# Weight slots of 1 MB stored as two blocks of 4 KB rows in place of one block of 8 KB rows

**Trace summary.** The page is one execution under the profiler, slowest core; times in us unless marked ns, Lnnn a source line. Parts: engine busy times, 40 slices in busy tenths (PEclk is TensorE's granted clock), DMA queues, the critical chain, the costliest instruction groups (busy, mean ns, idle before and its releaser), DMA issues.

```text
span 801.7 us, 6238 instructions; the slowest of 8 cores (796.7 to 801.7 us)
## 1 busy us (share of the span) xinstructions
PE 587.1 (73%) x2633; PEld 215.1 (27%) x2633; DVE 128.7 (16%) x295; ACT 88.3 (11%) x158; POOL 3.2 (0%) x9
## 2 busy tenths in 40 slices
PE   3999987666667666676788977777666667756666
PEld 2454431111112111111233331313222222312124
DVE  3039410400040022004621000010101000000011
ACT  2002141100010021012121000010101000000012
POOL 1000000000000000000000000000000000000000
PEclk9999999999999999999767878788999998999999
DMA  8999999999999999999999999999999999999992
GB/s 277 346 341 338 339 336 339 338 342 342 342 336 345 336 343 340 340 344 334 340 341 341 337 338 338 337 341 341 336 342 340 338 339 341 331 348 336 343 323 84
DMA packets 38185, 265.63 MB, mean 331 GB/s; under 512 B 4399, under 2 KB 4847, under 8 KB 6157
## 3 DMA queue, kind: packets, MB, share of 16 engines
q1 hardware_dynamic: 37296, 263.73, 96.8%
q10 hardware_dynamic: 861, 1.49, 0.6%
HBM read 264.69 MB, written 0.52 MB: 331 GB/s over the span
## 4 chain that ended last, share of the span: by engine, by line
DMA 77%; PE 19%; DVE 2%; SPq 1%; ACT 0%; issue 0%; DVEq 0%; ACTq 0%
DMA ring<-w_ffn_in 31%; DMA ring<-w_gate 30%; DMA ring<-w_ffn_out 11%; PE psum L714 8%; PE psum L736 7%; DMA ring<-w_o 5%; PE psum L939 2%; DMA x<-x_window 1%; SPq L283 1%; PE psum L891 1%; PE psum L749 0%; DVE stats L482 0%; DVE ht_region L636 0%; DVE x L640 0%; PE psum L723 0%
## 5 line engine op out<-in xcount | busy, mean ns | idle before, releaser
L736 PE MATMUL psum<-ring,cmap_region 128*64 128x512 f32 x704 | 185.3, 660 | 72.5 <-DMA ring<-w_ffn_in 70.3
L736 PE MATMUL psum<-ring,ht_region 128*64 128x512 f32 x576 | 138.9, 603 | 58.5 <-DMA ring<-w_gate 58.3
L939 PE MATMUL psum<-ring,mixers 128*64 128x256 f32 x704 | 96.2, 431 | 31.0 <-ACT mixers L309 18.7
L736 PEld LDWEIGHTS psum<-ring,cmap_region 128*64 128x64 f32 x704 | 49.4, 146 | 202.5 <-DMA ring<-w_ffn_in 100.0
L309 ACT ACTIVATE mixers<-psum 64x512 f32<-64x512 f32 (+3 forms) x66 | 34.6, 528 | 419.3 <-PE psum L736 346.8
L736 PEld LDWEIGHTS psum<-ring,ht_region 128*64 128x64 f32 x576 | 36.8, 136 | 157.2 <-DMA ring<-w_gate 110.1
L939 PEld LDWEIGHTS psum<-ring,mixers 128*64 128x64 f32 x704 | 55.2, 154 | 68.9 <-ACT mixers L309 20.9
L714 PE MATMUL psum<-ring,ht_region 128*128 128x512 f32 (+1 forms) x160 | 64.7, 565 | 0.8 <-DVE ht_region L515 0.8
L604 DVE TENSOR_TENSOR g_sum<-psum,g_tmp 64x512 f32<-64x512 f32 x16 | 10.9, 682 | 217.4 <-ACT g_tmp L309 217.4
L668 DVE TENSOR_TENSOR mixers<-psum,mixers 64x512 f32<-64x512 f32 x11 | 7.5, 683 | 235.5 <-ACT mixers L309 235.5
L723 PE MATMUL psum<-ring,mixers 128*64 128x512 f32 x128 | 33.8, 666 | 14.1 <-DMA ring<-w_o 7.4
(11 more groups left out here) (118 smaller groups left out, 174.8 us busy)
## 6 DMA issues: line engine op xcount, KB each, us to landing
ring<-w_ffn_in SPq DMA_DIRECT2D x88, 1024.0 KB, 33.6
ring<-w_gate SPq DMA_DIRECT2D x64, 1024.0 KB, 34.3
ring<-w_ffn_out SPq DMA_DIRECT2D x43, 1024.0 KB, 33.7
ring<-w_o SPq DMA_DIRECT2D x16, 1024.0 KB, 34.7
ring<-w_branch SPq DMA_DIRECT2D x12, 1024.0 KB, 34.6
ring<-w_d SPq DMA_DIRECT2D x8, 1024.0 KB, 21.4
ring<-w_q SPq DMA_DIRECT2D x4, 1024.0 KB, 37.7
ring<-w_av SPq DMA_DIRECT2D x4, 1024.0 KB, 33.1
```

What stands on the lines that cost most here:

```text
L736: last_mm = mm(psum[half, bank, :], lhs[:, k, OWN], slot[:, i * NW:i * NW + NW], start=k == 1 or (k == 0 and bias_row is None), stop=k >= ...
L939: last_mm = mm(psum[half, c, 0:HW], f_t[:, j % 2, i, :], slot[:, at:at + HW], start=j == 0 and i == 0, stop=j == FC - 1 and i == SLOT_KT - 1)
```

**Timings so far.**

| What | Value |
|---|---|
| Measured time, median of 3 | 801.12 us |
| Profiled execution: span of its slowest core (cores 796.7 to 801.7) | 801.7 us |
| Moved by DMA, mean rate over the span | 265.63 MB, 331 GB/s |
| Of that the stream's queue (q1) | 263.73 MB, 37,296 packets |
| PE busy | 587.1 us (73%) |
| DVE, ACT busy | 128.7 us, 88.3 us |
| Chain that ended last, by engine | DMA 77%, PE 19%, DVE 2% |
| Issue to landing of a slot of `w_ffn_in` (median) | 33.6 us |

**Computes.**

```python
D_MODEL, SEQ, BRANCH_W, D_FF = 2048, 512, 512, 5632

h = rms_norm(x, norm_mix_pre)
z = h @ w_in                                   # 2048 x 3328, cut up among four mixers
y_a = gmlp_mixer(z_a, ...) @ a_w_out           # each w_out is 512 x 2048
y_b = sliding_window_attention(q, k, v, b_sinks) @ b_w_out
y_c = multiscale_pool(z_c, c_w_map, c_scale)
y_d = conformer_conv(z_d, ...) @ d_w_out
merged = sum(sigmoid(h @ w_gate[b] + b_gate[b]) * y[b] for b in range(4))   # w_gate: 4 x 2048 x 2048
x = x + rms_norm(merged @ w_o, norm_mix_post)  # 2048 x 2048
h2 = rms_norm(x, norm_ffn_pre)
gu = h2 @ w_ffn_in                             # 2048 x 11264
f = (silu(gu[..., :D_FF]) * gu[..., D_FF:]) @ w_ffn_out                     # 5632 x 2048
x = x + rms_norm(f, norm_ffn_post)
```

**Patch.** The host stores each slot as two blocks: the first 4 KB of all 128 partitions, then the second 4 KB of all 128. The DMA's two access patterns name partition, half and element in that order, so that it moves 256 packets of 4 KB, the two of a partition one after the other, and SBUF holds the same bytes at the same places. The four pieces of the last slot read their 2 KB rows from within the blocks. TensorE's code, the ring, the semaphores and the order of the stream are as they were.

```diff
                 if s < len(stream) - 1:
-                    sp.dma_start(ring[:, s % RING, :], w[name][i]).then_inc(landed[s % RING], 16)
+                    sp.dma_start(ring[:, s % RING, :].rearrange("p (h m) -> p h m", h=2),
+                                 w[name][i].rearrange("h p m -> p h m")).then_inc(landed[s % RING], 16)
                 else:
                     for k in range(PIECES):
                         piece = slice(k * NW, k * NW + NW)
-                        sp.dma_start(ring[:, s % RING, piece], w[name][i][:, piece]).then_inc(piece_landed[k], 16)
+                        sp.dma_start(ring[:, s % RING, piece],
+                                     w[name][i][k // 2, :, k % 2 * NW:k % 2 * NW + NW]).then_inc(piece_landed[k], 16)
...
+def half_rows(slots):
+
+    return np.ascontiguousarray(slots.reshape(-1, P, 2, SLOT // 2).transpose(0, 2, 1, 3))
...
         "w_ffn_out": by_rows(a["w_ffn_out"][0]),
     }
+    shared = {n: half_rows(v) for n, v in shared.items()}
     names = list(shared)
```

**Outcome.** New time over old: 1.0199, so slower.

The kernel takes 817.33 us (median of 4 runs, 816.22 to 817.44) where the kernel before took 802.13 us beside it (799.99 to 803.99). The ratio is 1.0199, with a 95% interval of 1.0177 to 1.0222: 2% slower, 15.2 us. In some executions the cores of one die show a lower granted clock and the kernel takes longer; the ratios, and the times of the last experiment, leave such executions out.

What follows compares the result with a forecast made beforehand. The stream of weights was taken to bound the kernel: 250 slots at 3.1 us, some 773 us, with start and tail the rest. The change added 0 us, give or take a few microseconds, so 801 us, range 792 to 812.

Steps and rivals of the forecast that it cites:

- The step that failed: Middle of the stream: memory shared by all is the limit and the packet's price hides under it, 0 us.
- the limit in the middle of the kernel: Middle, 16 DMA engines busy at 339 GB/s: estimated to be the memory shared by all, 0 us from the change.
- the packet's price: Each packet's fixed cost on its DMA engine, somewhere within 80 ns a packet, claimed to hide under the memory limit: 0 us.
- few engines near the end: End of stream: 1.6 engines at 25.6 GB/s each, mostly 2 KB packets, a fifth faster than one in the middle.
- The other side: Stream of weights: the kernel gets slower, because packets cost time that does not hide; 817 us, chance of slower 0.25.
- The strongest way to slower: Stream of weights: each packet costs its engine 8 ns that do not hide, 2% of 773 us, 817 us.
- all of slower: Whole kernel: the outcome of a time slower by over 0.5%, chance 0.25.
- Issuing stayed below the transfers: Issue of slots: 0.78 us each, doubled 1.6 us, against 3.1 us for the transfer, so no limit.
- The queue did hold fewer slots: DMA queue: full at about ten slots; if it counts packets, five, about 16 us of work, so nobody runs dry.

**Why the prediction was wrong.**

The prediction gave 801 us, 792 to 812, and the kernel took 817.33 us, 2% over the time before (ratio 1.0199, interval 1.0177 to 1.0222).

**The cause.** The change stored each 1 MB slot so that it is moved in 256 packets of 4 KB in place of 128 of 8 KB. Every DMA packet costs its engine 9 ns beside its bytes, and this kernel's DMA engines are busy nearly all the time (a share of 1.00 in the long stretches), so each extra packet lengthens the stream. The packet records of the trace show it: 309 ns for 8 KB in the median, 159 for 4 KB, 84 for 2 KB, which is 9 ns plus 75 ns for each 2 KB. With eight more packets on every engine in each of 249 slots, an engine's mean time for a slot went from 8 x 384.5 to 16 x 196.4 ns, 16.5 us in all, and the kernel lost 15.2 us. The rate in the long stretch from 400 to 770 us fell from 340 to 333 GB/s at a DMA share of 1.00 in both. With each slot again one block of 8 KB rows in HBM, and only the packets left at 4 KB, the kernel took 817.13 us; with packets of 2 KB it took 855.17 us, 53.3 more than before, where 24 more packets an engine at 9 ns on 249 slots make 53.8.

**The step that failed.** The prediction took the limit in the middle of the kernel for the memory that all cores share, and let the packet's price hide under it: 0 us. Its reason was that few engines near the end, from 785 to 794 us, moved 25.6 GB/s each with packets mostly of 2 KB, at 80 ns a packet, and sixteen in the middle only 21.2 each with 8 KB ones, so that small packets seemed a fifth faster. The two rates are right within their rounding, but they differ in load and hardly in size. Of the bytes in the stretch near the end more came in packets of 8 KB (28, all at 309 ns, 26.5 GB/s) than of 2 KB (69, all at 84 ns, 24.4 GB/s): at the same load the small packets were slower by 8%. What the middle has beyond that is stalls: a packet of 8 KB takes 384.5 ns on the mean there, and 309 where nothing holds it up.

But a stall that comes with the load isn't slack. Had a fixed ceiling of the memory held the engines, the stalls would have shrunk by what the packets added, from 75.5 ns for each 8 KB to 66.5 with 4 KB packets and 48.5 with 2 KB ones. They did not: 74.8 and 76.8 were measured. The price came on top of the wait. HBM Reference, in its Specifications (TRN2), of the Trainium skill puts a core's share of HBM at about 358 GB/s when its neighbour streams as well. By that rule a core that moves 340 is near the ceiling but not on it; the runs at 333 and 317 GB/s, which lost 15.2 and 53.3 us to their packets, agree that no ceiling was taking the price in.

**The other side was sized rightly, in part by luck.** The strongest way to slower was a price of 8 ns a packet that doesn't hide, for 817 us. It happened so: 9 ns by the packet records, and 66 ns for an engine's eight packets more, 8.3 each. But no row stood behind the 8 ns, and with the 9 ns alone the same sum gives 17.9 us more, some 819 us. It had been given too little weight: all of slower had a chance of 0.25. The number could have been had from the very stretch near the end that the prediction read: 84 ns for its 2 KB packets and 309 for its 8 KB ones fix both the 9 ns and the 27.3 GB/s.

**What held.** The stream bounds the kernel, and the DMA share stayed 1.00. Issuing stayed below the transfers: the first five issues took 0.6 to 1.5 us each, against 3.15 us for a slot. The queue did hold fewer slots. The prediction said five after ten, and at the start the sixth issue was the first to be held up, where it had been the eleventh; later on, 22.9 and 33.6 us from issue to landing make 7 and 11. It was also right that this alone doesn't slow the transfers: with 8 KB packets and a ring cut to 7 slots, 19.5 us under way, the packets still took 309 ns in the median and 385.2 on the mean. That kernel was slower by 0.9%, and its DMA share was 0.98 from 400 to 770 us: its engines ran idle at times.

**What stays open.** What makes three packets in ten of 8 KB longer than the median, and the 75 ns that this comes to, no run here shows; only that it goes with the bytes and not with the packets, and that it is gone near the end, where the streams of all cores run out. Of the 16.5 us some 1.3 did not show in the time. The idle time of an average engine fell by 1.7 us between the two traces, which is enough for it, but why it fell is not shown.

**What to carry to other kernels.**

Where the DMA share is 1.00 all the time, count the packets an engine gets, not only the bytes: here each was worth 9 ns, 2% at 4 KB for 8 KB and 6.6% at 2 KB. Before a cost is said to hide under a limit, take the median and the mean of one packet from the trace. Here the median was the engine's own pace, and what the mean adds is spare only if it shrinks when the engine is given more to do.

**What the runs showed of the hardware.**

- A packet on this queue took in the median 9 ns plus its bytes at 27.3 GB/s, for 4, 2048, 4096 and 8192 bytes, in every kernel that had such packets. DMA: Bandwidth & Descriptors, in "Where 436 GB/s comes from", of the Trainium skill gives 16 ports of 256 bits at 850 MHz, from which an estimate of 27.2 GB/s a port follows; the trace's 4096 B in 150 ns agree.
- The same page of the Trainium skill lists 512 B as the least transfer for line rate, in its Specifications. Measured here, packets of 4 KB already cost 2% against 8 KB, and of 2 KB 6.6%. The measurement decides: from 2 to 8 KB there was no step at a size, only the 9 ns for each packet; sizes between 4 B and 2 KB did not occur on this queue.
- Neither where the two halves of a row lie in HBM, 4 KB or 512 KB apart, nor one DMA of 1 MB or two of 512 KB made a difference: 817.33, 817.13 and 818.54 us, with runs that overlap.
- The stalls were 75 ns on the mean for each 8 KB over the stream, and none in a stretch near the end, at a share of 0.10, when the streams of all cores were running out.
- A ring of 10 slots was as good as one of 14 (ratio 1.0001). With 14 no more than some 11 slots were under way, 33.6 us from issue to landing, and with 10 it was 29.2 us.
